# Storing y as 64 prompt rows per 512-column piece and 4 sample rows apart, in a hybrid decoder step

**Profiler page.** The page is one execution under the profiler, slowest core; times in us unless marked ns, Lnnn a source line. Parts: engine busy times, 40 slices in busy tenths (PEclk is TensorE's granted clock), DMA queues, the critical chain, the costliest instruction groups (busy, mean ns, idle before and its releaser), DMA issues.

```text
span 822.0 us, 10436 instructions; the slowest of 8 cores (807.3 to 822.0 us)
## 1 busy us (share of the span) xinstructions
PE 762.6 (93%) x3861; PEld 532.0 (65%) x3861; DVE 642.3 (78%) x641; ACT 527.9 (64%) x649; POOL 308.7 (38%) x271
## 2 busy tenths in 40 slices
PE   3999999999789989999999899999999999999990
PEld 3899997666556546977756566555666665556550
DVE  4978236759555799665299899989999999798981
ACT  4834133667445787455288777877888777777762
POOL 3900001102200350100026786493865946344741
PEclk9999999999968888888699999999999999999995
DMA  8953225989999999998989999999999999999970
GB/s 250 329 172 92 87 81 133 226 283 304 176 238 265 317 304 277 301 311 274 304 262 334 322 338 340 323 340 321 344 316 341 324 335 331 329 342 307 348 261 30
DMA packets 62322, 224.17 MB, mean 273 GB/s; under 512 B 7503, under 2 KB 7581, under 8 KB 61740
## 3 DMA queue, kind: packets, MB, share of 16 engines
q1 hardware_dynamic: 59920, 216.99, 84.3%
q0 software_dynamic: 2208, 6.48, 2.7%
q10 hardware_dynamic: 144, 0.04, 0.0%
HBM read 221.95 MB, written 1.53 MB: 272 GB/s over the span
## 4 chain that ended last, share of the span: by engine, by line
PE 55%; DMA 16%; DVE 15%; POOL 5%; ACT 4%; issue 3%; SPq 0%; ACTq 0%; POOLq 0%; DVEq 0%
PE ps L931 28%; PE ps L913 13%; DVE w_lo L1332 11%; PE ps L1288 9%; DMA mk_t<-in_wall 5%; DMA w_raw<-in_wall 4%; DMA more_raw<-in_wall 4%; ACT w_hi L635 3%; DMA row_raw<-in_wall 2%; PE ps L944 2%; DVE m_lo L1608 1%; POOL st_out L590 1%; DVE a_lo L1342 1%; PE ps L1249 1%; POOL cvf L595 1%
## 5 line engine op out<-in xcount | busy, mean ns | idle before, releaser
L1332 DVE TENSOR_TENSOR w_lo<-w_raw,w_hi 128x1024 fp32r<-128x1024 f32 (+1 forms) x194 | 251.4, 1321 | 87.4 <-ACT w_hi L635 84.1
L635 ACT ACTIVATE w_hi<-w_raw 128x1024 fp32r<-128x1024 f32 (+2 forms) x196 | 202.9, 1045 | 132.6 <-PE ps L931 56.6
L931 PE MATMUL ps<-w_hi,c_hi 128*74 128x512 f32 (+1 forms) x368 | 146.4, 398 | 6.4 <-DVE w_lo L1332 5.0
L931 PE MATMUL ps<-w_hi,c_lo 128*74 128x512 f32 (+1 forms) x368 | 144.2, 392 | 0.0
L931 PE MATMUL ps<-w_lo,c_hi 128*74 128x512 f32 (+1 forms) x368 | 144.0, 391 | 0.0
L1332 DVE TENSOR_TENSOR w_lo<-more_raw,w_hi 128x1024 fp32r<-128x1024 f32 (+1 forms) x92 | 122.4, 1359 | 5.5 <-ACT w_hi L635 5.2
L635 ACT ACTIVATE w_hi<-more_raw 128x1024 fp32r<-128x1024 f32 (+1 forms) x92 | 95.6, 1046 | 24.4 <-DMA more_raw<-in_wall 12.5
L931 PEld LDWEIGHTS ps<-w_hi,c_hi 128*74 128x74 f32 x368 | 53.1, 144 | 48.0 <-DVE w_lo L1332 19.4
L590 POOL COPY st_out<-ext 128x8 f32<-128x8 f32 (+1 forms) x22 | 33.8, 1535 | 121.9 <-ACT ext L860 121.5
L931 PEld LDWEIGHTS ps<-w_lo,c_hi 128*74 128x74 f32 x368 | 53.1, 144 | 30.9 <-issue 0.4
L931 PEld LDWEIGHTS ps<-w_hi,c_lo 128*74 128x74 f32 x368 | 53.3, 145 | 27.4 <-issue 0.4
(11 more groups left out here) (339 smaller groups left out, 1471.2 us busy)
## 6 DMA issues: line engine op xcount, KB each, us to landing
w_raw<-in_wall SPq DMA_DIRECT2D x188, 512.0 KB, 12.3
more_raw<-in_wall SPq DMA_DIRECT2D x87, 512.0 KB, 17.8
y_raw<-in_wall SPq DMA_DIRECT2D x26, 512.0 KB, 16.7
row_raw<-in_wall SPq DMA_DIRECT2D x25, 512.0 KB, 17.6
mk_t<-in_wall SPq DMA_DIRECT2D x22, 512.0 KB, 14.3
mv_t<-in_wall SPq DMA_DIRECT2D x21, 512.0 KB, 14.8
kc<-in_wall SPq DMA_DIRECT2D x11, 512.0 KB, 17.7
vc<-in_wall SPq DMA_DIRECT2D x10, 512.0 KB, 17.7
```

The source lines that it names most:

```text
L635: nc.scalar.activation(dst, src, ACT.Copy).then_inc(hi_ready, 1)
L931: m = nc.tensor.matmul(out, a[:, k, s:e], w, start=first and b == 0 and t == 0, stop=last and b == len(ks) - 1 and t == 2)
L1332: tt(w_lo[:, n % SP, 0:w], raw_of(n), w_hi[:, n % SP, 0:w], ALU.subtract).then_inc(lo_ready, 1)
```

**Old kernel.**

- runs of before: 825.72, 824.38, 825.46 us (median 825.46)
- span of the profiled execution (slowest core, 6): 822.0 us
- spans of the 8 cores in it: 807.3 to 822.0 us
- PE busy: 762.6 us, 93% of the span
- DVE, ACT, POOL busy: 642.3, 527.9, 308.7 us
- HBM read, written by the core: 221.95 MB, 1.53 MB
- PE busy from 800 to 805 us, from 805 us on: 2.30 us, none

**Task.**

```python
y = x * lax.rsqrt(jnp.mean(x * x, axis=-1, keepdims=True) + EPS) * final_norm   # rows of D_MODEL = 2048
```

**Patch.** SP's four stores take 64 rows each (the core's own prompt rows) in place of 74. The 4 sample rows are stored by a fifth DMA, of all 2048 columns, from ACT's queue, once all four pieces are scaled. The final wait counts five DMAs. Rows 0, 1 and 66 to 69 of the device tensor aren't written any more.

```diff
@@ -469,8 +469,9 @@
                 unit(n)
             for n in range(4):
                 sp.wait_ge(y_done[n % 2], n // 2 + 1)
-                sp.dma_start(outs["y"][:, GW * n:GW * n + GW], fn_bc[:, GW * n:GW * n + GW]).then_inc(y_out, 16)
-            sp.wait_ge(y_out, 64)
+                y = slice(GW * n, GW * n + GW)
+                sp.dma_start(outs["y"][HALO:NPQ, y], fn_bc[HALO:NPQ, y]).then_inc(y_out, 16)
+            sp.wait_ge(y_out, 80)
@@ -898,6 +899,9 @@
             for n in (1, 3):
                 y = fn_bc[:, GW * n:GW * n + GW]
                 nc.scalar.activation(y, y, ACT.Copy, scale=rsx[:, 2:3]).then_inc(y_done[n % 2], 1)
+            for n in range(2):
+                act.wait_ge(y_done[n], 2)
+            act.dma_start(outs["y"][QS:NQ, :], fn_bc[QS:NQ, :]).then_inc(y_out, 16)
```

**Forecast.** The y stores' landing on two DMA engines was taken to set the end. SP's release moving from 821.6 to 809.8 us gives 11.8 us, less 0.2 for stragglers: 825.5 - 11.6 = 813.9 us, range 811.3 to 816.3.

**Outcome.** Run time went down by 1.2%.

The changed kernel takes 815.9 us (median of 4 runs, 814.9 to 828.1) against 825.6 us before (824.4 to 826.9). The ratio is 0.9881 with a 95% interval of 0.9865 to 0.9896, a gain of 8.6 to 11.1 us. 11.6 us were forecast. The profiled execution took 814.9 us with a span of 812.8 us on its slowest core, 4. (The run of 828.1 us had two cores of 826 us at a granted clock of 0.929; the ratio leaves it out.)

The account below looks back on a forecast made before the run.

Parts of the forecast that it names:

- The landing of the y stores sets the end, two engines carry it, and each core should gain the same: Program end: SP waits 13.1 us for stores on two of 16 DMA engines; every core gains the same amount.
- 64 rows lie on 16 engines because of their divisor: SP's y stores: the largest divisor up to 16 sets the engines, 2 for 74 rows, 16 for 64.
- ACT's store costs nothing and isn't last: Sample-row store on ACT's queue: through by 809.3 us, no later than SP's, and doesn't move the end.
- The issue doesn't get dearer by using more engines: SP's y stores: an issue stays at 0.39 us on average, as 128-row weight loads cost 0.33 us at least.
- The first packet 0.77 us behind its issue: SP's y stores: each piece's packets start 0.77 us behind its issue, the last at 808.9 us.
- Four packets of 80 ns, no backlog: Each engine's share of a y store: 0.32 us, less than the 0.39 us between issues; 0.2 us added.
- the writes are the limit: Rival at the y stores: device memory takes 51 GB/s whoever sends; gain 1.0 us, 824.5 us; chance 0.03.
- sixteen engines with SP's end: Main case at the final wait: SP's stores on 16 engines end last; 813.9 us, range 812.5 to 815.2; chance 0.80.
- a late store of ACT: Sample-row store landing at its dear bound, 811.1 us; with the runs' spread it sets the range's upper end, 816.3 us.
- the rivals with eight engines: Rival at SP's y stores: eight rows per engine, 64 rows on 8 engines; gain 10.7 us, 814.8 us; chance 0.06.
- with ACT's store last: Rival at the final wait: ACT's sample store ends last at 811.1 us; gain 10.5 us, 815.0 us; chance 0.08.

Follow-up runs that it names:

- e4: Changed kernel without ACT's sample-row store and its two waits; scaling start to span end 5.2 us, against 5.42 us in the changed kernel.
- e7: Changed kernel with SP's four stores taking 48 rows instead of 64; scaling start to span end 4.6 us, against 5.42 us.
- e8: Changed kernel with 72 rows in two SP stores of 1024 columns and no ACT store; scaling start to span end 5.4 us, against 5.42 us.
- e9: Changed kernel with SP's 64 rows in two stores of 1024 columns instead of four of 512; scaling start to span end 5.45 us, against 5.42 us.
- e3: Changed kernel with SP's four stores taking 72 rows and no ACT store; scaling start to span end 5.5 us, against 5.42 us.
- e12: The kernel of e3, timed: ratio 0.9878 (0.9829 to 0.9927) to the kernel before; scaling start to span end 5.5 us.
- e2: Changed kernel with SP's four stores taking 68 rows instead of 64; scaling start to span end 8.9 us, against 5.42 us.
- e10: e8 with its two 72-row stores repeated to a second, unread device tensor; scaling start to span end 7.9 us, 2.5 more than e8.
- e11: e9 with its two 64-row stores repeated to a second, unread device tensor; scaling start to span end 8.2 us, 2.75 more than e9.

**Why the prediction was right, and where a step failed.**

- **The landing of the y stores sets the end, two engines carry it, and each core should gain the same:** right. SP's wait went from 13.1 to 1.9 us, and the stretch from 15.5 or 15.6 us to 5.3 to 5.5 us on all eight cores.
- **64 rows lie on 16 engines because of their divisor:** right, and now shown for 62, 64, 68, 72 and 48 rows (2, 16, 4, 12 and 16 engines). The Trainium skill's rule (DMA: Bandwidth & Descriptors, "Why a DMA increments its semaphore by 16 and not by 1"), the largest number up to 16 that divides the outermost dimension, gives each of these counts, and four for the 4 sample rows; the traces agree with it in their closing packets.
- **ACT's store costs nothing and isn't last:** right to 0.2 us (e4).
- **"The issue doesn't get dearer by using more engines":** the sum built on it missed. The four issues took 1.55 us before and 2.61 us with 64 rows, so the last one starts 1.9 us behind the first instead of 1.2: 0.7 us. The sentence itself may hold, since 48 rows on sixteen engines cost 0.42 us (e7). The ground for the step, the weight loads' 0.33 us, was a load of 128 rows and said nothing of a store of 64.
- **"The first packet 0.77 us behind its issue":** missed by 0.4 us, also with 64 rows alone.
- **"Four packets of 80 ns, no backlog":** missed. Behind the last issue the packets needed from 811.0 to 811.9 us, 0.9 us, where 0.3 + 0.2 were put down. Longer packets are only a small part of that: the 34.4% of q1 over 5 us of sixteen engines are 107 ns per row, closing packets included, and the same reckoning (10.9% over 16 us, 296 rows) gives 94 ns before. Four rows are then 0.43 us, still less than an issue. What fills the rest of the 0.9 us isn't shown.

The three terms are 1.5 us together, and that is the difference between the forecast stretch from the first issue to the end (810.4 - 806.95 = 3.45 us) and the measured one (4.9 us). They are not independent: e8 and e9, with half as many issues, end no earlier, and 557 to 590 KB at about 200 GB/s are 2.8 to 3.0 us by themselves. In e3 and e12 cheap issues bring about 0.5 us on the even-numbered cores and nothing on the others, where a few engines end late. The rival "the writes are the limit" was thus wrong in its number (51 GB/s) and right in its kind: a limit stands at four to five times that, and the gain was 11.6 - 1.5 = 10.1 us by the stretch, 9.7 by the medians.

That the measured 815.9 us lies inside the range (811.3 to 816.3) owes something to luck. The prediction gave the case that came true, sixteen engines with SP's end, a range of its own, 812.5 to 815.2 us, and the measured time lies above it. The wider bound was there for a late store of ACT, which didn't happen. The span ends 4.1 us behind ACT's last scaling, where 2.3 was expected, and SP waits 1.9 us instead of 1.3. By the number alone the rivals with eight engines (814.8) and with ACT's store last (815.0) lie nearer than the forecast; the sixteen closing packets per store and e4 tell them from what happened.

No version that stores all of y beat the changed kernel beyond doubt. e3 reaches the same with a shorter edit.

**What to carry to other kernels.**

When the last wait of a program is on a store, divide the bytes by the time and look at the DMA share: 2/16 with a queue that has nothing else to do is a row count with no large divisor. Choose the outermost dimension of a hardware-queue DMA so that 12 or 16 divides it, even at the price of a few unread rows; count closing packets per store to see what it got. Don't extrapolate the rate of one engine to sixteen: here the speed-up of the transfer ended at 190 to 260 GB/s.

**What the runs showed of the hardware.**

- Stores of 64 rows cost a median of 0.56 to 0.60 us per issue on every core, and their first packet comes 1.1 to 1.2 us behind it; with 48 rows on the same 16 engines, and with 62, 68, 72 and 74 rows, it is 0.36 to 0.42 us on the slowest cores and 0.7 to 0.8 us. The start partition, the row pitch in memory and a second queue's DMA were ruled out as its cause.
- The rate of SBUF to memory stores by number of engines: 51 GB/s on 2 (before), 84 to 98 on 4 (e2), 213 to 258 on 12 (e10), 213 to 242 on 16 (e11), in windows in the middle of the transfers.
- The cores differ by their number: with 74 rows the median issue is 0.36 to 0.37 us on the even-numbered ones and 0.41 to 0.42 on the odd, and with 72 rows in four stores the end comes 4.8 to 5.1 us behind the scaling's start on the even and 5.4 to 5.6 on the odd.
- Two rows more or fewer, 62 against 64, changed the end of the program by 8.8 us.
